# A start address of its own for every k tile of the ConvFFN's features

**Trace summary.** How to read it: one execution, slowest core, us unless ns; L and a number is a source line. 1 busy time by engine, 2 the same in 40 slices (tenths; PEclk the granted TensorE clock), 3 DMA queues, 4 the chain that set the end, 5 groups by cost and what they waited for, 6 DMA issues and landing times.

```text
span 2368.6 us, 44628 instructions
## 1 busy us (share of the span) xinstructions
PE 2354.7 (99%) x17242; PEld 2273.6 (96%) x17242; DVE 1407.6 (59%) x2107; ACT 919.6 (39%) x1283; POOL 312.1 (13%) x629
## 2 busy tenths in 40 slices
PE   9999999999999999999999999999999999999998
PEld 9978999999999999999999999999999999999998
DVE  6535568899897545445456645666654456666433
ACT  5334343433433444334333344333333333333432
POOL 1135110000002222333200011000000000000000
PEclk9999999999999999999999999999999999999998
DMA  8448645556658988999776544444445544444553
GB/s 245 147 133 246 176 145 181 176 173 206 207 174 263 310 293 290 300 338 312 239 262 201 184 152 151 152 153 151 152 150 152 154 152 157 154 150 152 155 149 114
DMA packets 176307, 458.70 MB, mean 194 GB/s; under 512 B 25226, under 2 KB 75002, under 8 KB 175968
## 3 DMA queue, kind: packets, MB, share of 16 engines
q1 hardware_dynamic: 142192, 370.84, 48.8%
q0 software_dynamic: 26128, 75.67, 10.0%
q10 hardware_dynamic: 7776, 9.35, 1.1%
HBM read 425.27 MB, written 27.52 MB: 191 GB/s over the span
## 4 chain that ended last, share of the span: by engine, by line
PE 96%; DVE 1%; ACT 1%; issue 1%; DMA 1%; SPq 0%; DVEq 0%; ACTq 0%
PE ps L803 88%; PE ps L1077 1%; PE ps L1030 1%; PE ps L876 1%; PE ps L1060 1%; DMA w_raw<-in_w_in 1%; PE ps L1000 0%; ACT w_hi L1129 0%; PE ps L943 0%; PE ps L992 0%; PE ps L888 0%; PE ps L983 0%; PE ps L979 0%; DVE w_lo L1406 0%; PE ps L840 0%
## 5 line engine op out<-in xcount | busy, mean ns | idle before, releaser
L1406 DVE TENSOR_TENSOR w_lo<-w_raw,w_hi 128x1024 fp32r<-128x1024 f32 (+2 forms) x630 | 750.7, 1194 | 776.4 <-ACT w_hi L1129 773.1
L803 PE MATMUL ps<-h_hi,w_hi 128*128 128x320 f32 x3696 | 1160.4, 314 | 2.2 <-DVE h_lo L1569 1.7
L803 PE MATMUL ps<-h_lo,w_hi 128*128 128x320 f32 x3696 | 1131.6, 306 | 0.0
L803 PE MATMUL ps<-h_hi,w_lo 128*128 128x320 f32 x3696 | 1125.1, 304 | 0.0
L1129 ACT ACTIVATE w_hi<-w_raw 128x1024 fp32r<-128x1024 f32 (+2 forms) x630 | 649.3, 1033 | 804.8 <-PE ps L803 776.1
L803 PEld LDWEIGHTS ps<-h_hi,w_hi 128*128 128x128 f32 x3696 | 694.0, 188 | 33.0 <-issue 28.1
L803 PEld LDWEIGHTS ps<-h_lo,w_hi 128*128 128x128 f32 x3696 | 694.2, 188 | 0.5
L803 PEld LDWEIGHTS ps<-h_hi,w_lo 128*128 128x128 f32 x3696 | 693.8, 188 | 0.0
L803 PE MATMUL ps<-y_hi,w_hi 128*128 128x320 f32 x688 | 213.3, 310 | 0.0
L803 PE MATMUL ps<-y_lo,w_hi 128*128 128x320 f32 x688 | 210.5, 306 | 0.0
L803 PE MATMUL ps<-y_hi,w_lo 128*128 128x320 f32 x688 | 209.2, 304 | 0.0
(11 more groups left out here) (329 smaller groups left out, 2069.9 us busy)
## 6 DMA issues: line engine op xcount, KB each, us to landing
w_raw<-in_w_in SPq DMA_DIRECT2D x250, 512.0 KB, 5.0
w_raw<-in_ffn_up SPq DMA_DIRECT2D x86, 512.0 KB, 3.9
w_raw<-in_ffn_gate SPq DMA_DIRECT2D x86, 512.0 KB, 3.8
w_raw<-in_ffn_down SPq DMA_DIRECT2D x80, 448.0 KB, 3.4
kpg<-in_cache_b_k SPq DMA_DIRECT2D x128, 128.0 KB, 4.6
vpg<-in_cache_b_v POOLq DMA_DIRECT2D x128, 128.0 KB, 5.1
kpg<-in_cache_a_k SPq DMA_DIRECT2D x128, 128.0 KB, 4.8
vpg<-in_cache_a_v POOLq DMA_DIRECT2D x128, 128.0 KB, 5.0
```

What stands on the lines that cost most here:

```text
L803: mm = mmul(bank[q][:, 0:T], wp[:, s, cols], xp[:, x.k0 + k, :], start=(x.first and k == 0 and t == 0), stop=(x.last and k == x.nk - 1 and ...
L1406: tt(w_lo[:, s, 0:n], w_raw[:, s, 0:n], w_hi[:, s, 0:n].bitcast(F32), ALU.subtract).then_inc(w_lo_done, 1)
```

**Timings so far.**

| | before |
|---|---|
| median of 3 runs | 2369.33 us (2369.23 to 2370.22) |
| span of the profiled execution | 2368.6 us |
| TensorE matmuls busy | 2354.7 us, 99% of the span, 17242 instructions |
| weight loads busy | 2273.6 us, 96% |
| VectorE busy | 1407.6 us, 59% |
| ScalarE busy | 919.6 us, 39% |
| GpSimd busy | 312.1 us, 13% |
| DMA | 458.70 MB, 194 GB/s over the span |

**Task.**

```python
def conv_ffn(h, conv_prev, ffn_up, ffn_gate, conv_w, conv_b, ffn_down):
    u = h @ ffn_up
    g = h @ ffn_gate
    ext = jnp.concatenate([conv_prev.astype(u.dtype), u], axis=1)
    c = conv_b
    for j in range(CONV_W):
        c = c + conv_w[j] * ext[:, j:j + t]
    y = (jax.nn.gelu(c, approximate=False) * g) @ ffn_down
    return y, ext[:, t:]
...
    f, c_new = conv_ffn(rmsnorm(x, norm_ffn), cprev, ffn_up, ffn_gate, conv_w, conv_b, ffn_down)
    x = x + f
```

**Change tried.** The feature buffers get gaps: one k tile of y_hi begins 1304 bytes after the last (326 elements of 4 bytes), one of y_lo 1320 bytes (330 elements). The features of the second part begin a further 8 bytes (y_hi) or 16 bytes (y_lo) in. All three uses, the write of y_hi, the write of y_lo and the product's reads, go through one function. The shapes read and written, the arithmetic, the order and the waits stay as they are; y_lo moves by 544 bytes.

```diff
@@ -339,8 +339,8 @@
         by_token = at(rq.at - R - 1280, rq.at - R - 1088)("by_token", [P, 2, 24])
 
 
-        y_hi = at(0, 28160)("y_hi", [P, KF1, T], F32R)
-        y_lo = at(28160, 56320)("y_lo", [P, KF1, T], F32R)
+        y_hi = at(0, 28704)("y_hi", [P, KF1, T + 6], F32R)
+        y_lo = at(28704, 57760)("y_lo", [P, KF1, T + 10], F32R)
         rf = at(misc_at, x1_at)
         cw = rf("cw", [P, 4, KF])
         cst = rf("cst", [P, KF, 16])
@@ -401,7 +401,18 @@
         NPOOL = a["cache_a_k"].shape[1]
         W = {n: a[n] for n in ("w_in", "w_pa", "w_pb", "w_pc", "w_out", "ffn_up", "ffn_gate", "ffn_down")}
         X = {"h": (h_hi, h_lo), "oc": (h_hi, h_lo), "h2": (h_hi, h_lo), "oa": (oa_hi, oa_lo), "ob": (ob_hi, ob_lo),
-             "m": (m_hi, m_lo), "y": (y_hi, y_lo)}
+             "m": (m_hi, m_lo)}
+
+        def feature(n):
+
+            i, late = n % KF1, n // KF1
+            return y_hi[:, i, 2 * late:2 * late + T], y_lo[:, i, 4 * late:4 * late + T]
+
+        def moving(job, k):
+            if job.src == "y":
+                return feature(job.wk + k)
+            xh, xl = X[job.src]
+            return xh[:, k, :], xl[:, k, :]
         z = (za, zb)
 
         def flat(x, how="p a b -> p (a b)"):
@@ -791,8 +802,8 @@
                         pe.wait_ge(split, BEFORE["y"] + job.wk + x.k0 + x.nk)
                     pe.wait_ge(w_lo_done, at + 1)
                     s = at % SLOTS
-                    xh, xl = X[job.src]
                     for k in range(x.nk):
+                        xh, xl = moving(job, x.k0 + k)
                         cols = slice(k * P, (k + 1) * P)
 
                         if job.kind == "ki":
@@ -800,7 +811,7 @@
                         elif job.kind == "pc" and job.opens:
                             pe.wait_ge(split, BEFORE["oc"] + x.k0 + k + 1)
                         for t, (wp, xp) in enumerate(((w_hi, xh), (w_hi, xl), (w_lo, xh))):
-                            mm = mmul(bank[q][:, 0:T], wp[:, s, cols], xp[:, x.k0 + k, :],
+                            mm = mmul(bank[q][:, 0:T], wp[:, s, cols], xp,
                                       start=(x.first and k == 0 and t == 0), stop=(x.last and k == x.nk - 1 and t == 2))
                     mm.then_inc(w_used, 1)
                     at += 1
@@ -1144,7 +1155,7 @@
                     squares(job.n, job.n)
                 elif job.kind == "gate":
                     act.wait_ge(bank_free, j + 1)
-                    fn(y_hi[:, job.n % KF1, :], yt[:, job.n % 2, :], ACT.Copy).then_inc(rounded, 1)
+                    fn(feature(job.n)[0], yt[:, job.n % 2, :], ACT.Copy).then_inc(rounded, 1)
                 elif job.kind == "d2":
                     act.wait_ge(bank_free, j + 1)
                     squares(job.n, KD + job.n)
@@ -1508,8 +1519,8 @@
                     ins.then_inc(cv_made, 1)
                 elif job.kind == "gate":
                     dve.wait_ge(rounded, BEFORE["y"] + n + 1)
-                    i = n % KF1
-                    tt(y_lo[:, i, :], yt[:, n % 2, :], y_hi[:, i, :].bitcast(F32), ALU.subtract).then_inc(split, 1)
+                    y_h, y_l = feature(n)
+                    tt(y_l, yt[:, n % 2, :], y_h.bitcast(F32), ALU.subtract).then_inc(split, 1)
 
             def dense(n):
                 nonlocal at
```

**Predicted.** TensorE was taken to bound the whole kernel, the product line alone for 88% of the span. Removed 0 and added 0 gave 2369.3 us; the prediction was 2369.0 us, range 2363.5 to 2372.0.

**Effect.** New time over old: 1.0028, so close to no change.

The change is slower: 2376.09 us (2375.49 to 2376.78, 7 runs) against 2369.24 us (2369.19 to 2370.22, 7 runs), ratio 1.0028, 95% interval 1.0017 to 1.0038, so 6.85 us more.

What follows compares the result with a forecast made beforehand.

Steps and rivals of the forecast that it cites:

- The frame: Whole kernel: TensorE on the last chain for 96% of the span; change acts only on ffn_down's 2064 matmuls.
- the 11.0 ns: ffn_down matmuls: 144.3 ns measured against 133.3 ns for 320 columns; 2064 x 11.0 ns = 22.7 us at most returnable.
- a fixed cost of switching weights: ffn_down matmuls: explains the 11.0 ns excess, so removed 0, added 0; within 0.2% had 0.66.
- a collision with other engines' accesses: ffn_down matmuls against VectorE, ScalarE and DMAs: would scatter durations, which were constant to 1 ns; no separate chance.
- the sum: Whole kernel: removed 0, added 0, giving 2369.3 us.
- a collision between the moving stream and the weight load: Inside TensorE in ffn_down: shared low address bits, the case for faster, up to 22.7 us; over 0.2% faster had 0.22.
- The way to slower that was named: ffn_down tiles off a read-unit boundary need one more unit: 12 us, or 1 to 2 us if smaller; slower had 0.12.

**Why the prediction was wrong.**

The forecast was no change, 2369.0 us in a range of 2363.5 to 2372.0, with 0.12 on slower; it was 2376.09 us.

The frame held. TensorE was said to set the end and only the 2064 matmuls of ffn_down to be touched, with the pace as the one question. Up and gate kept 144.2 ns per matmul (1387 in the same 200 us before and after), the writers of the features stayed at 472 ns and went from 484 to 486 ns, and the chain grew by 6.3 us, which is 2064 x 3.04 ns.

The step that failed is the reading of the 11.0 ns that each matmul takes above the 133.3 ns that its 320 columns take at 2.4 GHz. They were put down to a fixed cost of switching weights, because the durations were constant to 1 ns and a collision with other engines' accesses would scatter; so the sum had nothing added, where the chain grew by 6.3 us. Constancy excluded those engines, but not a cost that depends on the addresses of TensorE's own two operands. The layout before keeps the relation the same for every k tile (one to the w_hi tiles, another to the w_lo tiles, whose buffer begins 32 bytes further modulo 256): moving tiles 1280 bytes apart and weight tiles 512 apart are both multiples of 256, and 256 bytes is the period at which the pace repeated when the features walked in steps of 64. A quantity that never varied from tile to tile could not show that it mattered. The trace before did hold a sign against one fixed cost: the three matmuls of a k tile, all of one shape, had steps of 148.33, 143.33 and 141.67 ns to the next start.

The forecast did name a collision between the moving stream and the weight load, but only as the case for faster, up to 22.7 us. The sign was open: nothing showed whether the old relation was a good or a bad one. It is the best of the relations that were held over several tiles. Ten offsets, 0 among them, gave 144.45 ns at 0 and 146.7 to 148.8 ns at the other nine with hi and lo moved together; a constant 8 bytes gave 149.56 ns and 2379.97 us.

The way to slower that was named, one more read unit for a tile off a boundary, with 1 to 2 or 12 us, is not the main cause. With every tile on a multiple of 64 bytes and the residues still walking, the kernel took 2374.12 us, 4.65 us over the one before. Whether starts that are no multiple of 16 bytes cost something on top stays open.

So the main cause: the change broke a fixed relation, modulo 256 bytes, between the moving feature tiles and the weight tiles, and the 2064 matmuls went from 144.45 to 147.49 ns. That it is the relation was shown from both sides: all buffers moved by 32 bytes together gave 2369.45 us, ratio 0.9999; the weights alone moved by 32 bytes, features untouched, gave 2383.99 us as the median of runs from 2379.33 to 2389.41 us, with the feature matmuls at 145.18 ns in the profiled run of 2379.47 us. A collision with the engines that fill the weight buffers would depend on the same relation, but the trace after the change speaks against it: steps during which VectorE worked for over 90% of the time took 147.1 ns on average and those with it under 10% took 147.7, ScalarE gave 147.2 and 147.7, and the quarter of the steps with the most DMA packets under way took 147.1 ns, that with the fewest 148.2. So a collision between the two reads of TensorE itself is the likeliest reading, but no run watched the memory.

**What to carry to other kernels.**

A pace that is constant over a whole kernel can still depend on addresses, if the layout gives every tile the same residue: look at the strides of both matmul operands before calling the excess a fixed cost. Where moving and stationary tiles step by multiples of 256 bytes, padding or moving one of them can change TensorE's pace (by 0.4 to 3.5% of the touched matmuls here, always to the worse); if it is tried, several constant offsets fit in one run, read from the steps between starts. An address that "looks unaligned" is not the first thing to look for: with both operands shifted by 32 bytes together the time did not change, with either one shifted alone it did.

**What the runs showed of the hardware.**

The step of a 320-column fp32r matmul, with its weight load beside it, was anything from 144.45 to 149.56 ns in the mean of 2064 at a granted clock of 1.00, with only the place of its operands changed.

The Trainium skill, in "SBUF — State Buffer", section "Who interferes with whom", gives TensorE two independent read ports, one for the moving operand and one for the weights, and says that it never waits on anyone. The timing here does not fit independence: weights moved by 32 bytes, with the moving operand in place, changed the step from 144.45 to 145.18 ns. The measurement decides on the pace; which part of the memory is shared is not shown.

Features at the same addresses, against weight tiles at the same residue modulo 256, ran at 147.47 ns in the first part of the product and 145.92 ns in the second, when they walked in 64-byte steps, and the kernel with moved weights had runs from 2379.33 to 2389.41 us where the others stay within about 2 us. Off the good relation, the pace depends on more than the addresses; what it is stays open.
